# One transformer layer with experts: fixed first unit, nine narrow widths, attention and experts in one block

## What was changed

Attention and experts become one block; the barrier between them goes, and the unit table's semaphore is shared. Lists of semaphores, one to a head or slice, become single counters. Unit 0 is always expert 0: its weights are loaded during the last attention tile, and its rows are gathered (all 256) without the table. The classes become 64 to 256 in steps of 8, so nine up to 128, and the 128-wide body uses the two halves too. The semaphores of phase a are cleared by GpSimd at the start of the joint block.

```diff
-NARROW = (96, 112)
-WIDTHS = NARROW + tuple(range(P, UNIT + 1, 8))
+WIDTHS = tuple(range(P // 2, UNIT + 1, 8))
...
 # phase b, sync engine
+            if tile.last:                       # in load_x, after the load of xa
+                sp.wait_ge(sc_mm, HEADS * TILES)
+                sp.wait_ge(qz_v, 2 * TILES)
+                sp.wait_ge(yb_p, TILES)
+                first_weights((0, 1))
+                sp.wait_ge(av_mm, HEADS * TILES)
+                first_weights((2, 3))
...
+            if tile.last:                       # in carry, after xb <- xa
+                biases()
+                sp.wait_ge(pr_mm, 2 * TILES)
+                first_weights((4, 5))
...
-            sp.wait_ge(tab_v, 1)
-            sp.wait_ge(m.idx_in, 16)
-            e = field_of(sp, m, 0, 0, E - 1)
-            for i in range(2):
-                expert_weights(sp, m, d, i, e).then_inc(m.c_w[i], 16)
...
 # phase b, GpSimd
+        nc.clear_and_free_semaphores(m.done_sems)
...
-            pool.wait_ge(tab_v, 1)
-            slots_of(nc, m, d, 0, 16)
-            gather(nc, m, d, 0)
+        pool.wait_ge(x3_out, 16 * TILES)
+        pool.dma_start(m.idx[:], d.slots[0:UNIT, :].rearrange("(b p) c -> p b c", p=P)).then_inc(m.idx_in, 16)
+        pool.wait_ge(m.idx_in, 16)
+        for b in range(UB):
+            rows_of(nc, m, d, b)
...
 # phase b, VectorE, the sort key of the units
+        nc.vector.scalar_tensor_tensor(key, m.row[:], 1.0, key, ALU.is_ge, ALU.mult)
+        dve.drain()
...
 # phase c, sync engine
+        sp.wait_ge(tab_v, 1)
             count = n_units(sp)
-            e = expert_of(sp, 0)
-            for b in range(UB):
-                sp.wait_ge(xg_in[b], 16)
-            for i in range(2, SLOTS):
-                expert_weights(sp, m, d, i, e).then_inc(w_in[i], 16)
...
 # phase c, TensorE
-                return ((0, P),) if n >= P else ((0, HALF), (HALF, HALF))
+            return ((0, P),) if n > P else ((0, HALF), (HALF, HALF))
...
-            go(width_of(pe, 0), (), 0, "first")
+        width_reg = pe.alloc_register("width_of_next")
+        pe.reg_mov(width_reg, width_of(pe, 0))
+        pe.br("any_width")
...
-    for phase in (phase_a, phase_b, phase_c):
-        sems, banks = [], []
+    for phases in ((phase_a,), (phase_b, phase_c)):
+        sems = []
...
+        with nc.Block() as block:
+            for phase in phases:
-            phase(nc, m, d, sem, lambda name, shape: stack.enter_context(nc.psum_tensor(name, shape, F32)))
-        nc.all_engine_barrier()
-        nc.clear_and_free_semaphores(sems)
-        nc.all_engine_barrier()
+                    phase(nc, m, d, sem, lambda name, shape: stack.enter_context(nc.psum_tensor(name, shape, F32)), block)
+        m.done_sems = sems
+    nc.clear_and_free_semaphores(m.done_sems)
```

More of the change, by code:

```diff
@@ L631, in _ @@
             for b in range(2):
-                tile(b, TILES - 2 + b, TILES - 1 + b, TILES + b, b == 0)
+                tile(b, 2 * i + b, count[b], count[b + 1], True)
+        for b in range(2):
+            tile(b, TILES - 2 + b, TILES - 1 + b, TILES + b, b == 0)
 ORDER = [("stage", 0, 0), ("norm_q", 0, 2), ("choose", 0, 3), ("values", 6, 1),
@@ L741, in phase_b @@
         sem(x) for x in ("sx_mm", "mxx_v", "exx_a", "px_v", "tx_mm", "pxT_v", "pxT_a", "vx_mm", "oxT_a"))
-    xo_mm, x3_v = ([sem(f"{n}{i}") for i in range(2)] for n in ("xo_mm", "x3_v"))
+    xo_mm, x3_v = sem("xo_mm"), sem("x3_v")
     sq3_a, ms3_v, pw3_p, h3_a, tr_mm, rT_v, rT_a = (
@@ L1325, in _ @@
             dve.drain()
-            nc.vector.tensor_scalar(m.nun[:], m.cnt[:], float(UNIT), 1.0, ALU.is_gt, ALU.add)
+            nc.vector.tensor_scalar(ssx, ssx, EPS, None, ALU.mult)
+            dve.wait_ge(sqq_a, tile.n)
+            nc.vector.reduce_sum(ssq, sqq.rearrange("p (h e) -> p h e", h=XH), AX_X)
             dve.drain()
-            for r in range(2, SEQ // UNIT):
-                nc.vector.scalar_tensor_tensor(m.nun[:], m.cnt[:], float(r * UNIT), m.nun[:], ALU.is_gt, ALU.add)
-                dve.drain()
@@ L1332, in _, with scores_x, weigh_x @@
+        def scores_x(i, tile):
+            dve.wait_ge(sx_mm, tile.n)
+            nc.vector.reduce_max(nmx, Y[:].rearrange("p (h k) -> p h k", h=XH), AX_X)
             dve.drain()
-            expert, before, many, first, width, key, rank = (m.tcol[:, i:i + 1] for i in range(7))
-            nc.vector.tensor_scalar(m.le[:], m.cum[:], m.row[:], None, ALU.is_le)
+            nc.vector.tensor_scalar(nmx, nmx, -1.0, None, ALU.mult).then_inc(mxx_v, 1)
+        def weigh_x(i, tile):
+            dve.wait_ge(exx_a, tile.n)
+            nc.vector.reciprocal(rsx, rsx)
@@ L1335, in _, with turn_x @@
             dve.drain()
-            nc.vector.reduce_sum(expert, m.le[:], AX_X)
-            nc.vector.tensor_tensor(m.tmp[:], m.le[:], m.nun[:], ALU.mult)
+            for h in range(XH):
+                last = nc.vector.tensor_scalar(px[:, h, :], px[:, h, :], rsx[:, h:h + 1], None, ALU.mult)
+            last.then_inc(px_v, 1)
+        def turn_x(i, tile):
+            dve.wait_ge(tx_mm, tile.n)
+            nc.vector.tensor_copy(pxT[:, 0:4, :], Y[:, 0:512].rearrange("p (j t) -> p j t", j=4)).then_inc(pxT_v, 1)
@@ new lines, in project_x, with turn_r @@
+        def project_x(c, tile):
+            dve.wait_ge(xo_mm, part(tile, c))
+            dve.wait_ge(x2_in, tile.n * 16)
+            at = slice(c * 512, (c + 1) * 512)
+            nc.vector.tensor_tensor(xb[:, at], Y[:, at], xb[:, at], ALU.add).then_inc(x3_v, 1)
+        def turn_r(i, tile):
+            dve.wait_ge(tr_mm, tile.n)
+            for k in range(KD // 2):
+                last = nc.vector.tensor_scalar(pxT[:, k, :], Y[:, k * P:(k + 1) * P], m.g_ffn[:, k:k + 1], None, ALU.mult)
+            last.then_inc(rT_v, 1)
+            dve.wait_ge(sq3_a, tile.n)
+            mean(ssr, D).then_inc(ms3_v, 1)
@@ L1338, in _, with choose @@
+        def choose(i, tile):
+            dve.wait_ge(rt_mm, tile.n)
+            dve.wait_ge(b_small, 32)
+            dve.wait_ge(pw3_p, tile.n)
+            nc.vector.scalar_tensor_tensor(lg, Y[:, 0:E], pw[:, 2:3], b_r[:], ALU.mult, ALU.add)
             dve.drain()
-            nc.vector.reduce_sum(before, m.tmp[:], AX_X)
+            nc.vector.max(top[:], lg)
             dve.drain()
-            nc.vector.tensor_tensor(before, m.row[:], before, ALU.subtract)
-            nc.vector.tensor_scalar(m.le[:], m.ef[:], expert, None, ALU.is_equal)
+            nc.vector.tensor_scalar(gsum[:, 0:1], top[:, 0:1], -1.0, None, ALU.mult).then_inc(top_v, 1)
+            nc.vector.max_index(topi[:], top[:], lg)
@@ L1350, in _, with rank @@
             dve.drain()
-            nc.vector.tensor_tensor(many, many, before, ALU.subtract)
-            nc.vector.tensor_scalar(first, first, float(E * SEQ - UNIT), None, ALU.min)
+            nc.vector.reduce_sum(mask[:], oneh[:].rearrange("p k e -> p e k"), AX_X).then_inc(mask_v, 1)
+        def rank(i, tile):
+            after(dve, scat, tile, 16 * TOPK)
+            nc.vector.tensor_copy(pay[:, :, 0], tok[:])
+            dve.wait_ge(eg_a, tile.n)
+            nc.vector.reciprocal(gsum[:, 2:3], gsum[:, 1:2])
@@ new lines, in _ @@
+        dve.drain()
+        dve.wait_ge(cnt_mm, 1)
+        dve.wait_ge(t_consts, 6)
+        nc.vector.tensor_copy(m.cnt[:], att[:, 0:E])
+        dve.drain()
+        nc.vector.tensor_scalar(m.nun[:], m.cnt[:], float(UNIT), 1.0, ALU.is_gt, ALU.add)
+        dve.drain()
+        for r in range(2, SEQ // UNIT):
+            nc.vector.scalar_tensor_tensor(m.nun[:], m.cnt[:], float(r * UNIT), m.nun[:], ALU.is_gt, ALU.add)
+            dve.drain()
+        nc.vector.tensor_tensor_scan(m.cum[:], m.one[:], m.nun[:], 0.0, ALU.mult, ALU.add)
@@ new lines, in _ @@
+        dve.drain()
+        expert, before, many, first, width, key, rank = (m.tcol[:, i:i + 1] for i in range(7))
+        nc.vector.tensor_scalar(m.le[:], m.cum[:], m.row[:], None, ALU.is_le)
+        dve.drain()
+        nc.vector.reduce_sum(expert, m.le[:], AX_X)
+        nc.vector.tensor_tensor(m.tmp[:], m.le[:], m.nun[:], ALU.mult)
+        dve.drain()
+        nc.vector.reduce_sum(before, m.tmp[:], AX_X)
+        dve.drain()
+        nc.vector.tensor_tensor(before, m.row[:], before, ALU.subtract)
@@ new lines, in _ @@
+        nc.vector.tensor_scalar(m.le[:], m.ef[:], expert, None, ALU.is_equal)
+        dve.drain()
+        nc.vector.tensor_tensor(m.tmp[:], m.le[:], m.cnt[:], ALU.mult)
+        nc.vector.tensor_scalar(expert, expert, float(E - 1), None, ALU.min)
+        nc.vector.tensor_scalar(before, before, float(UNIT), 0.0, ALU.mult, ALU.max)
+        dve.drain()
+        nc.vector.reduce_sum(many, m.tmp[:], AX_X)
+        nc.vector.scalar_tensor_tensor(first, expert, float(SEQ), before, ALU.mult, ALU.add)
@@ new lines, in _ @@
+        dve.drain()
+        nc.vector.tensor_tensor(many, many, before, ALU.subtract)
+        nc.vector.tensor_scalar(first, first, float(E * SEQ - UNIT), None, ALU.min)
+        dve.drain()
```

(229 more changed lines are left out.)

1824 lines of the change are left out of this document (784 added, 1040 removed).

## The program it belongs to

```python
def _moe(h, w_router, b_router, w_gate_up, b_gate_up, w_down, b_down):
    logits = (hf @ w_router) + b_router
    top_val, top_idx = lax.top_k(logits, TOP_K)          # 4 of 32
    gates = jax.nn.softmax(top_val, axis=-1)
    ...                                                  # tokens sorted by expert
    act = _clamped_swiglu(xb @ w_gate_up[e] + b_gate_up[e])   # 1024 x 2048
    return act @ w_down[e] + b_down[e]                        # 1024 x 1024
    ...
    out = zeros.at[sorted_tok].add(sorted_gate * y_sorted)
```

## Where the time went without the edit

| | us |
|---|---|
| median of three runs (2548.96 to 2558.75) | 2554.45 |
| the profiled execution's own time | 2542.42 |
| its span | 2540.9 |
| TensorE matmul busy | 2390.6 (94%) |
| VectorE busy | 929.7 (37%) |
| unit table ready | 925.0 |
| first expert matmul starts | 952.70 |
| start of the second unit | 994.75 |
| last expert matmul ends | 2523.2 |

### Profiler output for the unedited kernel

The page is one execution under the profiler, slowest core; times in us unless marked ns, Lnnn a source line. Parts: engine busy times, 40 slices in busy tenths (PEclk is TensorE's granted clock), DMA queues, the critical chain, the costliest instruction groups (busy, mean ns, idle before and its releaser), DMA issues.

```text
span 2540.9 us, 55393 instructions
## 1 busy us (share of the span) xinstructions
PE 2390.6 (94%) x22689; PEld 2079.6 (82%) x22690; DVE 929.7 (37%) x2550; ACT 590.2 (23%) x1425; POOL 268.3 (11%) x328
## 2 busy tenths in 40 slices
PE   7999996899999739999999999999999999999997
PEld 4768674455555429999999999999999999999997
DVE  1333232344444324445444434334333333332221
ACT  2111111234333212332222221221222111111111
POOL 0000001011111111111111111011011100000000
PEclk9999997999999869999999999999999999999998
DMA  8500004100100149999999988888877776666630
GB/s 310 63 13 17 0 1 173 62 34 34 43 34 34 57 144 371 370 374 367 342 341 328 315 293 292 282 291 287 276 269 258 266 265 232 225 228 224 216 122 16
DMA packets 239901, 499.84 MB, mean 197 GB/s; under 512 B 16768, under 2 KB 19352, under 8 KB 239792
## 3 DMA queue, kind: packets, MB, share of 16 engines
q1 hardware_dynamic: 223568, 452.90, 49.5%
q0 software_dynamic: 16224, 45.34, 8.8%
HBM read 460.58 MB, written 33.42 MB: 194 GB/s over the span
## 4 chain that ended last, share of the span: by engine, by line
PE 61%; issue 1%; DVE 0%; POOL 0%; DVEq 0%; POOLq 0%; ACT 0%; ACTq 0%
PE c_gu L1528 38%; PE c_gu L1548 19%; PE c_y L1502 2%; PE c_tr L1495 2%; POOL out L1435 0%; DVE c_gu L1654 0%; DVE xT L1659 0%; DVEq L1412 0%; DVE y L1667 0%; ACT yT L1647 0%; POOLq L111 0%; POOLq L104 0%; DVEq L1677 0%; ACTq L1647 0%; POOLq L1453 0%
## 5 line engine op out<-in xcount | busy, mean ns | idle before, releaser
L1528 PE MATMUL c_gu<-xT,w 128*64 128x96 f32 (+10 forms) x11264 | 975.4, 274 | 24.6 <-issue 24.6
L1528 PEld LDWEIGHTS c_gu<-xT,w 128*64 128x64 f32 (+1 forms) x11264 | 964.8, 165 | 30.8 <-issue 30.5
L1548 PE MATMUL c_gu<-aT,w 128*64 128x96 f32 (+10 forms) x5632 | 492.6, 273 | 0.3 <-issue 0.2
L1548 PEld LDWEIGHTS c_gu<-aT,w 128*64 128x64 f32 (+1 forms) x5632 | 477.0, 161 | 6.8 <-issue 4.6
L1642 ACT ACTIVATE sg<-g 128x256 f32<-128x256 f32 x256 | 106.7, 417 | 872.8 <-DVE g L1682 872.8
L1667 DVE TENSOR_SCALAR y<-c_y,cur 128x512 f32<-128x512 f32 x128 | 93.2, 749 | 530.8 <-PE c_y L1502 530.3
L1682 DVE TENSOR_SCALAR g<-c_gu,bg 128x256 f32<-128x256 f32 x256 | 123.8, 484 | 405.2 <-PE c_gu L1528 398.0
L1647 ACT ACTIVATE yT<-c_gu,bd 128x256 f32<-128x256 f32 x256 | 121.5, 474 | 332.2 <-PE c_gu L1548 332.2
L388 PE MATMUL a_cv<-hT,w_in_sb 128*128 128x128 f32 x1536 | 175.8, 277 | 1.3 <-DVE hT L547 1.3
L388 PEld LDWEIGHTS a_cv<-hT,w_in_sb 128*128 128x128 f32 x1536 | 174.5, 194 | 1.7 <-DVE hT L547 1.7
L126 POOL DMA_INDIRECT xg<-h_rows,idx x66 | 63.4, 961 | 841.0 <-PE c_tr L1495 816.1
(11 more groups left out here) (268 smaller groups left out, 1756.9 us busy)
## 6 DMA issues: line engine op xcount, KB each, us to landing
w<-in_w_gate_up SPq DMA_DIRECT2D x128, 2048.0 KB, 9.5
w<-in_w_down SPq DMA_DIRECT2D x64, 2048.0 KB, 9.0
xin<-in_x SPq DMA_DIRECT2D x16, 512.0 KB, 14.6
w_in_sb<-in_w_in SPq DMA_DIRECT2D x1, 6144.0 KB, 17.8
w_xkv_sb<-in_w_xkv SPq DMA_DIRECT2D x2, 2048.0 KB, 13.9
w_in_sb<-in_w_in SPq DMA_DIRECT2D x1, 4096.0 KB, 30.1
w_out_sb<-in_w_out SPq DMA_DIRECT2D x1, 4096.0 KB, 25.7
xin<-xin SPq DMA_DIRECT2D x8, 512.0 KB, 2.9
```

The lines of the kernel that those rows point to most:

```text
L1528: last = nc.tensor.matmul(gup[at:at + m_, j % 4, half * UNIT:half * UNIT + n], w[i][:, k, c + 2 * at + half:c + 2 * (at + m_):2], xT[:, k, ...
L1548: last = nc.tensor.matmul(gup[at:at + m_, i % 4, 0:n], w[s_][:, k, c + at:c + at + m_], aT[:, k, 0:n], start=(k == 0), stop=(k == FS - 1))
```

## A guess before measuring

The expert stage was taken as bound by TensorE matmul time, with DMA engines also full in the narrowest units. 11 + 3.5 + 3 + 7.6 + 6.3 + 4 + 2 - 6 - 2 = 29 us less: 2525 us, range 2505 to 2543.

## Measured

New time over old: 1.0039, so close to no change.

| | before | after |
|---|---|---|
| median, us (13 runs each) | 2553.63 | 2560.39 |
| the profiled execution: time, span | 2542.42, 2540.9 | 2565.42, 2563.7 |
| TensorE matmul busy | 2390.6 | 2375.6 |
| first expert matmul starts | 952.70 | 949.72 |
| first unit, its rows | 42.05 us, 96 | 52.9 us, 136 |

The ratio of after to before is 1.0039, 95% interval 1.0025 to 1.0053: the change made the kernel slower by some 10 us of 2550. TensorE has 15 us less work and the span is longer. The two profiled executions stand 22.8 us apart, more than the medians (6.8), as the one before lies 11 us under its median and the one after 5 us above; the six narrow units are compared within the profiles, the kernels by their medians and ratios.

What follows compares the result with a forecast made beforehand.

Steps and rivals of the forecast that it cites:

- the price of the code: TensorE in the expert stage: a far jump from unit 0 to unit 1 and more changes of body add 6 us.
- The narrow units' gain: Six 96-wide expert units: 85 rows, 27 us of matmul, go, but weights at 383 GB/s take 35.8 us each; 2 us counted.
- The widths from 104 to 128: Expert units 112 and 128 wide: steps of 8 save 7.6 and 6.3 us, split columns 4 us more.
- the split columns: The five 128-wide expert units: splitting the columns gives 0.8 us each more, 4 us.
- The price of a row: Expert units' matmul time by width: 0.315 us for a row.
- The hand-over: Attention to experts: fixed unit 0, early weights and gather save 11 us at the start, 3.5 in the first unit; barrier 3.
- the barrier between projection and attention: Between projection and attention: the barrier gives perhaps 3 us.
- Small transfers held up: Last attention tile: early expert weight loads may hold up its small transfers, adding 2 us.
- The way to the other side: Six narrow units wait for weights, clock falls, 12 us more each; early start lost; 2585 us; slower by over 0.5%: 0.04.

## Review

### Why the prediction was wrong

The prediction was 2525 us, 2505 to 2543, with 87% for a gain of over 0.5%; 2560.39 was measured, 0.39% slower than before (0.25 to 0.53). It had given 9% to a time within 0.5% of before, where the result lies.

**The step that failed** was the price of the code. The prediction gave 6 us to "a far jump in TensorE's code from unit 0 to unit 1, and more changes of body". A body is the copy of TensorE's code for one width class; a unit, one expert with its rows, runs the body of its width; the body is cold when the unit before did not run it. The changes of body cost some 37 us by the ratios (30 to 45 with their intervals), and this is the main cause of the outcome: with the narrow bodies kept and all fed 96 rows the kernel took 1.0088 of the time of the kernel before, and with the same rows and weight bytes but one 96-wide body in their place 0.9941. In the profiles the six narrow units took 250.2 us against 219.9.

The mechanism is this. The narrow bodies have about 1,580 matmuls and weight loads, seven packets of 16 KB, each: four bodies fewer moved 28 packets fewer (108 for 136). Six units of up to 96 rows had one body before and have five now (64, 72, 80, 88, 96), and all but one of them run once. TensorE waited 4.4 to 5.6 us at four entries to a body that followed one run once (to 72, 88, 96 and 104 rows), up to 2.1 us at ends of code blocks inside the units, and ran the first matmuls after those four waits at the lower clock level (4.11 us for 64 matmuls against 2.23). Blocks of code came 6.29 us apart where two gaps follow each other in the gate-up matmuls, and seven of them, 44.0 us by that estimate, are what the cold units of 80, 88 and 96 rows took: 44.4, 44.6 and 44.0 us. The unit that repeated its body took 29.6. While TensorE waits it frees no weight slot, so the DMA engines, full otherwise, went idle as well.

With half the weight bytes the entries of the units of 88 and 96 rows waited 2.33 and 1.90 us in place of 5.50 and 5.26: the fetch is slow mostly because the DMA engines are full. The register and branch instructions that pick the next body are the same at a cheap entry, so they are not the wait.

I had seen small waits at the changes of body before the change (0.5 us from 96 to 112 rows) and had put that price on all; but the 96-wide body had run six times by then. From a repeated body to the next class in order the entry stayed cheap in every profile (at most 1.3 us). The price could have been read in the profile before the change. Its first unit, cold, has gaps of 0.87 and 1.07 us after 372 and 499 matmuls. And its entry from 152 to 168 rows, which skips the class between them, waited 3.44 us although the 152-row body had run four times; those to 200 and 232 rows, which skip classes too, waited 3.64 and 2.62.

**The narrow units' gain, "I count only 2 us"**: wrong too, for another reason. The prediction took the bytes of one unit over the highest rate, 13.7 MB at 383 GB/s or 35.8 us, as its floor (369 GB/s over the 36.1 us of such a unit are 13.3 MB, which would be 34.8). With one 72-wide body for three units the two that repeated it took 29.2 and 29.8 us, with the DMA engines full (share 1.05, 366 GB/s) but the weights ahead. With classes 72, 96, 104 and on the kernel took 0.9910 of the time before, against 0.9941 with classes from 96. In the changed kernel the narrower rows gave back 6.8 us in the six units (243.4 for 250.2), some 12 by the ratios (1.0039 against 1.0088), whose intervals allow 6 to 19.

**The widths from 104 to 128, 17.9 us**: right in kind, too large in size. The prediction had steps of 8 in place of 16 save 24 rows in six units and 20 in five, and the split of the weight tile into two halves of columns 4 us more. The kernel with classes from 96 is at 0.9941, the one with the old classes and the same hand-over at 0.9983, so these widths give 0.42%, about 11 us, with intervals that allow 4 to 17; in the two profiles the eleven units took 5.9 us less (477.8 for 483.6). Three reasons can be read there. Only one of the five units of 128 rows fell into the class of 120, so 8 rows went and not 20. Four units had the split columns, which saved 0.8 us each as predicted (46.2 for 47.0). And two changes of body more are included: the entry to 128 rows, behind a 120-row body run once, waited 3.17 us and then took 6.60 us for 64 matmuls in place of 3.72. The price of a row, given as 0.315 us, is 0.32 by the profile before (46.96 less 36.58 us, over 32 rows), which changes little. The steps of 8 and the split columns were not run each by itself.

**The hand-over, 11 + 3.5 + 3 us**: mis-sized. The prediction had the fixed first unit bring the start of the experts 11 us forward and shorten the first unit by 3.5, and the barrier between projection and attention give 3. With the old classes and the new hand-over alone the kernel took 2543.55 us against 2547.59, 4 us, at the edge of what can be told from none (ratio 0.9983, to 1.0002). The first expert matmul came 5.1 us earlier there (947.64 for 952.70) and not 11. One reason is that the transposes now wait for the gathered rows, which can be fetched only once the last lists of tokens are written; they came 4.6 us earlier. The idle before the first expert matmul stayed at 7 us, and no run shows what fills it. The first unit gained nothing: expert 0 has 136 rows, its body would take 48.5 us in its place in the order, and took 53.1. The barrier between projection and attention can hardly be seen: GpSimd's first copy in attention came 0.65 us earlier (419.41 against 420.06).

**Small transfers held up, 2 us**: not contradicted. In the changed kernel's profile the last tile's scatter into the lists was 8.1 us later than before (923.90 for 915.81). Of these 4.8 had come up by the first tile's scatter, where single groups of eight matmuls ran at the lower clock (5.78 us for 3.60), long before the early weight loads; 3.3 came up later, and no run took them apart.

**The way to the other side** was the nearest: TensorE waits for weights again and again in narrow units, the clock falls, 12 us more for each of the six units, 2585 us in all. Waits and clock are there, but what TensorE waits for is code, and the six units took 243 us where six in one 96-wide body took 220, 4 more for each. The prediction had given 4% to a kernel slower by over 0.5%.

Taken one after another by ratios: hand-over 0.17% less, widths from 104 up 0.42% less, the narrow classes with their four bodies more 0.98% more. They add up to the 0.39% measured because each is the difference to the run before it, so the sum is no check of its own.

### What to carry to other kernels

A specialised body of code has a price when it is run once and TensorE goes through it faster than its code arrives, and the price has to be read at such a body, not at one that loops. The number to compare is the time of the body when warm with its blocks of code times the time for one: 29.6 us against seven times 6.29 here. Where the matmuls are wider no such wait was seen between neighbouring classes: the bodies of 176 and 184 rows, each behind one that had run once, were entered without idle time, at some 60 us a unit and four or five packets. Before adding classes ask how many units fall in each: one 72-wide body for three units gave 7 us over classes from 96 (2528.74 for 2536.18), where five bodies for six units lost 25. And where the DMA engines are full, code is one more stream that waits with the rest, so that a wait of TensorE for code also stops the weights that it would have freed buffers for.

### What was unexpected of the hardware

The fetch of code grows slow with the load of the DMA engines: entries of 5.50 and 5.26 us at 358 to 372 GB/s, 2.33 and 1.90 us at about 216 GB/s. A body of seven 16 KB packets is kept when it is repeated: with classes of 96 rows and up the six narrow units in one body took 36.3 us each from the second on (36.8 the last, with its change of body), without a gap, and the last four of them moved no instruction packet. By the Trainium skill, page "Runtime: NRT & Kernel Launch", section "Instruction fetch mechanics", the memory of TensorE for code is 128 KiB, or 2,048 instructions; a body of seven packets is 112 KB and fits, and the trace agrees. The same section calls the cost of a block's border mostly hidden; here gaps of 1.43 and 2.07 us stood at two borders of one unit, and the measurement decides.

Why a repeated body makes the entry to the next one cheap (1.33 and 1.06 us) is argued from this, not shown by a run: the first packet for it would have been fetched during the repeat. The counts leave room for just that: with classes from 96 the first unit in the body moved six packets, the second one, and the others none up to the entry to 104 rows, which waited 1.07 us.
